# Two transfers of the output projection ahead of the last four modulation and gate rows

**Profile.** The page is one execution under the profiler, slowest core; times in us unless marked ns, Lnnn a source line. Parts: engine busy times, 40 slices in busy tenths (PEclk is TensorE's granted clock), DMA queues, the critical chain, the costliest instruction groups (busy, mean ns, idle before and its releaser), DMA issues.

```text
span 337.4 us, 4196 instructions; the slowest of 8 cores (326.2 to 337.4 us)
## 1 busy us (share of the span) xinstructions
PE 278.5 (83%) x1218; PEld 225.3 (67%) x1218; DVE 256.4 (76%) x340; ACT 178.7 (53%) x270; POOL 4.2 (1%) x9
## 2 busy tenths in 40 slices
PE   0130868789999799599999479989999999999995
PEld 0010757578787577368688367778888888888883
DVE  0688599994989974986888577954879679788783
ACT  1441225374939229637560076585758559468550
POOL 1030000000000000000000000000000000000000
PEclk9999999999999899969999968866888888888887
DMA  4999999991399765199199999983899999999101
GB/s 86 291 259 269 280 263 258 289 323 83 124 286 305 283 162 212 41 342 297 54 200 321 231 321 295 361 301 137 234 310 322 314 340 299 324 327 333 66 0 62
DMA packets 41773, 81.00 MB, mean 240 GB/s; under 512 B 1872, under 2 KB 19480, under 8 KB 40728
## 3 DMA queue, kind: packets, MB, share of 16 engines
q1 hardware_dynamic: 41408, 80.03, 77.2%
q0 software_dynamic: 240, 0.68, 1.1%
q10 hardware_dynamic: 104, 0.03, 0.0%
HBM read 80.22 MB, written 0.52 MB: 239 GB/s over the span
## 4 chain that ended last, share of the span: by engine, by line
PE 42%; DVE 21%; DMA 10%; issue 10%; ACT 10%; SPq 4%; DVEq 1%; ACTq 0%
PE ps L443 13%; PE ps L445 13%; PE ps L447 13%; DMA raw<-in_w_ada 7%; ACT ht_f L865 4%; DMA raw<-in_w_out 3%; DVE lo L1086 3%; DVE acc L1172 3%; DVE acc_k L1100 2%; ACT hi L824 2%; DVE wkv_lo L1139 2%; DVE acc L1184 2%; SPq L402 1%; PE ps L767 1%; ACT ht_hi L869 1%
## 5 line engine op out<-in xcount | busy, mean ns | idle before, releaser
L1086 DVE TENSOR_TENSOR lo<-raw,hi 128x1024 fp32r<-128x1024 f32 x86 | 100.9, 1221 | 11.8 <-ACT hi L824 11.7
L824 ACT ACTIVATE hi<-raw 128x1024 fp32r<-128x1024 f32 x86 | 85.4, 1051 | 19.3 <-DMA raw<-in_w_out 18.2
L443 PE MATMUL ps<-wkv_hi,ht_hi 128*128 128x512 f32 x128 | 43.4, 421 | 20.7 <-DVE ht_lo L1145 20.7
L445 PE MATMUL ps<-wkv_lo,ht_hi 128*128 128x512 f32 x128 | 40.8, 401 | 0.0
L443 PEld LDWEIGHTS ps<-wkv_hi,ht_hi 128*128 128x128 f32 x128 | 22.8, 196 | 26.5 <-issue 23.4
L447 PE MATMUL ps<-wkv_hi,ht_lo 128*128 128x512 f32 x128 | 40.2, 396 | 0.0
L443 PE MATMUL ps<-hi,h_hi 128*128 128x512 f32 x64 | 29.3, 458 | 1.3 <-DVE h_lo L1410 1.3
L445 PEld LDWEIGHTS ps<-wkv_lo,ht_hi 128*128 128x128 f32 x128 | 24.9, 194 | 5.6
L445 PE MATMUL ps<-lo,h_hi 128*128 128x512 f32 x64 | 28.3, 443 | 0.0
L447 PEld LDWEIGHTS ps<-wkv_hi,ht_lo 128*128 128x128 f32 x128 | 24.6, 192 | 5.6
L447 PE MATMUL ps<-hi,h_lo 128*128 128x512 f32 x64 | 28.3, 442 | 0.0
(11 more groups left out here) (180 smaller groups left out, 439.3 us busy)
## 6 DMA issues: line engine op xcount, KB each, us to landing
raw<-in_w_mlp SPq DMA_DIRECT2D x32, 1024.0 KB, 13.8
raw<-in_w_ada SPq DMA_DIRECT2D x32, 512.0 KB, 9.5
raw<-in_w_ada SPq DMA_DIRECT2D x8, 1024.0 KB, 10.8
raw<-in_w_in SPq DMA_DIRECT2D x7, 1024.0 KB, 11.6
wkv_f<-in_w_in SPq DMA_DIRECT2D x8, 512.0 KB, 8.6
stg<-x_later SPq DMA_DIRECT2D x5, 512.0 KB, 8.3
raw<-in_w_out SPq DMA_DIRECT2D x4, 512.0 KB, 10.9
raw<-in_w_out SPq DMA_DIRECT2D x2, 1024.0 KB, 12.2
```

Of the source, the lines that this page charges most:

```text
L443: pe.matmul(b, thi, w, start=first, stop=False)
L445: pe.matmul(b, thi, w, start=False, stop=False)
L824: act.activation(hi_half(n), raw_half(n), ACT.Copy).then_inc(s_whi, 1)
L1086: dve.tensor_tensor(lo_half(n), raw_half(n), hi_half(n).bitcast(F32), ALU.subtract).then_inc(s_wlo, 1)
```

**Starting point.**

| | us |
|---|---|
| time before, median of 3 runs (333.13 to 336.0) | 335.94 |
| time of the profiled execution | 339.22 |
| its span, slowest core (core 6) | 337.4 |
| TensorE busy | 278.5 |
| VectorE busy | 256.4 |
| ScalarE busy | 178.7 |

**Reference program.**

```python
ada = (c_act @ w_ada + b_ada)[:, None, :]
shift1, scale1, gate1, shift2, scale2, gate2 = jnp.split(ada, 6, axis=-1)
h = rms_norm(x, norm1_g) * (1.0 + scale1) + shift1
proj = h @ w_in
...
mixed = jnp.concatenate([attn.astype(x.dtype), ret.astype(x.dtype)], axis=-1) @ w_out
x = x + gate1 * mixed
h = rms_norm(x, norm2_g) * (1.0 + scale2) + shift2
x = x + gate2 * (jnp.square(jax.nn.relu(h @ w_mlp1)) @ w_mlp2)
```

**Change tried.**

`out` 0 and `out` 1 move in the queue ahead of `mod2` 6, `gate` 6, `mod2` 7 and `gate` 7. By the rule of the ring, `mod2` 7 then takes the buffer of `out` 0 and `gate` 7 that of `out` 1, and `out` 2 and 3 take those of `mod2` 6 and `gate` 6. In VectorE's order the splits of `out` 0 and 1 come ahead of the last sums; ScalarE splits the third half ahead of the values of block 7.

```diff
 MIXED = [...
-         ("rg", 0), ("rg", 1), ("mod2", 3), ("gate", 3), ("mod2", 4), ("gate", 4), ("mod2", 5), ("gate", 5), ("mod2", 6),
-         ("gate", 6), ("mod2", 7), ("gate", 7)]
-STREAM = [("mod1", _k) for _k in range(KT)] + WEIGHTS[:1] + MIXED + WEIGHTS[7:]
+         ("rg", 0), ("rg", 1), ("mod2", 3), ("gate", 3), ("mod2", 4), ("gate", 4), ("mod2", 5), ("gate", 5), ("out", 0),
+         ("out", 1), ("mod2", 6), ("gate", 6), ("mod2", 7), ("gate", 7)]
+STREAM = [("mod1", _k) for _k in range(KT)] + WEIGHTS[:1] + MIXED + WEIGHTS[9:]
...
-            for u in WEIGHTS[7:]:
+            for u in WEIGHTS[9:]:
                 load(u)
...
             weight_hi(FIRST_OUT)
             weight_hi(FIRST_OUT + 1)
+            weight_hi(FIRST_OUT + 2)
 
             values(7)
-            weight_hi(FIRST_OUT + 2)
             weight_hi(FIRST_OUT + 3)
...
             keys(6)
-            mod2_row(6)
+            weight_lo(FIRST_OUT)
             dve.wait_ge(s_in, 1)
             dve.tensor_tensor(inn[:, :, :].rearrange("p a b -> p (a b)"), ps[:, B_TURN, :], cst[:, C_DEC:C_DEC + RH * P], ALU.mult).then_inc(s_inn, 1)
+            weight_lo(FIRST_OUT + 1)
+            mod2_row(6)
+            weight_lo(FIRST_OUT + 2)
+
+            keys(7)
+            weight_lo(FIRST_OUT + 3)
             gate_row(6)
             mod2_row(7)
             gate_row(7)
-            weight_lo(FIRST_OUT)
-            weight_lo(FIRST_OUT + 1)
-
-            keys(7)
-            weight_lo(FIRST_OUT + 2)
-            weight_lo(FIRST_OUT + 3)
             dve.wait_ge(s_rgc, 1)
```

**Predicted.** The prediction took the stream of weights to bound the kernel where the change acts. It summed 6.5 us won, all lost, and 4.2 more: 335.94 + 4.2 = 340.1 us, between 336 and 344.5.

**Effect.** The edit cost 4.1% of the run time.

The change made the kernel slower: 348.45 us (median of 4 runs, 346.29 to 351.03) against 335.01 us before (4 runs on the same chip, 333.13 to 336.0), a ratio of 1.0411 with a 95% interval of 1.0313 to 1.0509. Medians and ranges here are of all runs; ratios leave out the slow ones, in which the cores of one die ran at a lower granted clock and took longer. The profiled execution of after took 346.29 us, its slowest core 344.5 us; in both profiles core 6 is the slowest.

The account below looks back on a forecast made before the run.

Parts of the forecast that it names:

- The way and the standstill behind it: Output projection: `mod2` 7 and `gate` 7 wait for buffers freed after block 7, holding `out` 2; 6.5 us won, all lost.
- when `out` 2 lands: Weight queue after its restart: at 317 GB/s plus some 2 us to start, `gate` 7 lands about 204, `out` 2 207.5.
- how long its split and the norm take before `ron`: Ahead of the group norm: 2.00 us of ScalarE splits and about 0.9 of small steps; `ron` at 210.4 instead of 206.23.
- all behind `ron` only shifts: After the norm's output: what follows depends on `ron` and shifts with it, 4.2 us in the sum.
- TensorE's wait for `out` 0 goes: After block 7: `out` 0 and 1 land before it ends, so TensorE's 6.55 us idle goes.
- `mod2` 7 is issued some 4.4 us after block 7, `gate` 7 at 8.9: Output projection begun at 189.6: second half done and `mod2` 7 issued at 194, fourth and `gate` 7 at about 198.5.
- The MLP gives nothing back: MLP: filled by TensorE, 93.42 of 94 us; its weights start later but still ahead of it, so no time returns.
- The strongest way to the other side: Emptied queue brings `gate` 7 and `out` 2 by about 203, `ron` at its old time, 336 us; within 1% given 0.26.

**Why the prediction was wrong.**

The prediction was 340.1 us, in 336 to 344.5; the kernel took 348.45. The way and the standstill behind it were right, the size was not: 4.2 us forecast over the 335.94 us of before known then, 13.4 measured (348.45 against 335.01). Three terms failed: when `out` 2 lands, how long its split and the norm take before `ron` (the normed output of the retention part), and that all behind `ron` only shifts. They were 2.0, 1.9 and 2.3 us too small on core 6, the slowest.

The main cause of the slowdown: `mod2` 7 and `gate` 7 take the buffers of `out` 0 and `out` 1, which TensorE gives back only after block 7 (the last block of keys and values), and the in-order queue stands still behind them, 15.6 and 4.1 us. With just these two rows put into buffers of their own, and everything else as changed, the kernel took 337.04 us, 1.0019 of before (0.9966 to 1.0072), and `ron` started 14.07 us after block 7 instead of 23.19 (medians of the cores). With the kernel before made to hold its queue ahead of `out` 2 until the fourth half of the output projection was used, and nothing else changed, it took 347.04 us, 1.0358 of before.

Point by point, what was forecast and what core 6 showed, counted from the end of block 7:

- TensorE's wait for `out` 0 goes. Right: 6.55 us before, none after.
- `mod2` 7 is issued some 4.4 us after block 7, `gate` 7 at 8.9. Right: 3.7 and 8.3.
- `gate` 7 lands at 14.4 and `out` 2 at 17.9, by an estimate of 2 us to start and 317 GB/s from there. **This term was mis-sized**: 16.2 and 19.9, 2.0 us late. The queue did not come back at that rate. The DMA view of 197 to 216 us has 40 slices of 0.475 us (busy tenths of the DMA engines, and what they moved):

```profile
DMA  0029479986000053799898999999979979999899
GB/s 0 0 52 241 103 276 431 466 362 259 17 0 0 0 43 34 198 181 224 164 216 233 362 388 371 362 345 397 388 293 336 267 224 302 259 345 293 297 289 285
```

  `mod2` 7 alone takes the slices from 198 to 202 us. `gate` 7 is issued at 201.99, its first bytes are in the slice that starts at 203.65, and from 204.6 to 207.5 the engines are 0.7 to 0.9 busy at 164 to 233 GB/s; behind that it is 224 to 397. By the slices (an estimate) 1.5 MB had come since this second restart when the sum of `gate` 7 began, and 2.6 MB when the split of `out` 2 did, where these units are 1 and 2 MB: what stands behind them shared the engines. The Trainium skill, "DMA: Bandwidth & Descriptors", section "Anatomy of one DMA — SWDGE (gpsimd) path", says that DMA engines do not wait on semaphores; the wait is held by the sequencer that issues. The trace agrees: it is the issues on SyncE that come late, `mod2` 7's at 197.45 and `gate` 7's at 201.99, behind waits of 15.6 and 4.1 us for TensorE.
- `ron` starts 2.9 us after the split of `out` 2 begins: 2.00 us of ScalarE's splits and about 0.9 of small steps. **Mis-sized**: 4.8 us (213.60 to 218.38). Behind ScalarE's splits, which end at 215.60, VectorE's split of `out` 2 ends at 215.99, and from the norm's statistics to `ron` it takes 2.48 us, after as before:

```profile
214.76 1.23 DVE L1086 TENSOR_TENSOR lo<-raw,hi 128x1024 fp32r<-128x1024 f32 x1 [1.92 <-ACT hi L824]
215.90 0.88 DVE L1356 BATCH_NORM_STATS2 bn<-ps 128x6 f32<-128x128 f32 x4
```

```profile
203.75 0.89 DVE L1356 BATCH_NORM_STATS2 bn<-ps 128x6 f32<-128x128 f32 x4 [0.17 <-PE ps L702]
```

  The first two lines are after's; the third is before's, where `ron` starts at 206.23. The 0.9 us left the statistics on VectorE out.
- Everything after `ron` just shifts. **This step failed**: 20.19 us from `ron` to the first MLP matmul became 22.48. TensorE had idled 10.69 us for the gate's sum and 4.53 for `ron`, its granted clock was 0.50 (the 1.2 GHz level) from 210 to 220 us and 0.55 in the next 10, and a pair of 512-column matmuls of the output projection (L445) took 1.05 us where the trace before, at a granted clock of 0.81 from 210 to 220 us, has 0.70 in that place:

```profile
226.04 1.05 PE L445 MATMUL ps<-lo,mixr_hi 128*128 128x512 f32 x2
```

```profile
212.04 0.70 PE L445 MATMUL ps<-lo,mixr_hi 128*128 128x512 f32 x2
```

  The Trainium skill, "TensorE: Matmul & The Clock Gate", section "What's actually happening", has an idle array at 1.2 GHz and a busy one at 2.4. The trace agrees, with 0.50 after that idle time and 1.00 from 230 to 240 us. This loss isn't the standstill's alone: with both rows in buffers of their own TensorE still idled 4.32 us for `ron` on the slowest core, the clock was 0.60 from 210 to 220 us, and the same stretch took 22.37 us (median of the cores).
- The MLP gives nothing back. It took 7.34 us less in the traced pair, with the granted clock at 0.97 where before's trace has 0.81; the prediction had taken that trace's MLP as fixed.
- The strongest way to the other side was that the emptied queue brings `out` 2 in early enough that nothing is lost, 336 us. It did not: `ron` came 7.95 us later after block 7, not at its old time.

From block 7 to the MLP core 6 lost 7.95 + 2.29 = 10.2 us where 4.2 were forecast; the medians over the cores give 7.3 + 2.15 = 9.5. The measured ratio stands for 10.5 to 17 us (335.01 times 0.0313 and 0.0509). About 4 us of the median difference of 13.4 are not found between block 7 and the MLP, and in which stage they lie stays open. The traced pair can't show it: the MLP of before ran there at a granted clock of 0.81 and took 7.34 us more than after's at 0.97. That trace of before was long as a whole. Its median core took 335.0 us; in the four of 13 later runs of before in which no core's mean clock was under 0.95 it was 328.6 to 329.7, against 341.2 to 343.0 in the four runs of after.

**What to carry to other kernels.**

In a ring of buffers fed by one in-order queue, moving a transfer forward also changes whose buffer the later ones wait for. List for each unit behind it the use that frees its buffer, and look for one that lies past the stage being sped up: it stops the whole queue, here at 40 GB/s for 10 us where 263 had flowed in the kernel before. Price such a stop with what stands behind it, and not by the standstill alone: here the landing after the restart came 2.0 us later than by the full rate, the split and norm that then stand in the chain took 1.9 us more than counted, and the stretch after TensorE's idle time 2.3 us more, on core 6.

**What the runs showed of the hardware that was not expected.**

TensorE's granted clock in the MLP differed between cores and between executions by 7 to 9 us of time, more than half of what the change cost. The windows of all cores before, from 240 to 326 us (cores 3 to 6), and those of the kernel with both rows in buffers of their own, from 240 to 324 us (cores 5 and 6); each line has the stretch, its us, the busy us of TensorE, its weight load, VectorE, ScalarE and GpSimd with their instructions, the granted clock, the DMA share and GB/s:

```profile
240.00:326.00 86.00, 86.00 (x343) 71.75 (x342) 69.70 (x67) 57.95 (x67) 0.00 (x0) 0.81 0.84 269
...
240.00:326.00 86.00, 76.78 (x346) 61.70 (x344) 68.80 (x68) 54.45 (x62) 0.00 (x0) 0.99 0.78 258
...
240.00:326.00 86.00, 80.89 (x364) 65.07 (x363) 72.32 (x71) 60.78 (x69) 0.00 (x0) 1.00 0.83 278
...
240.00:326.00 86.00, 86.00 (x343) 71.79 (x342) 69.77 (x67) 58.37 (x67) 0.00 (x0) 0.81 0.84 270
```

```profile
240.00:324.00 84.00, 75.82 (x342) 61.10 (x341) 68.25 (x65) 56.87 (x64) 0.00 (x0) 1.00 0.81 265
...
240.00:324.00 84.00, 75.42 (x340) 60.48 (x339) 67.96 (x65) 56.50 (x64) 0.00 (x0) 1.00 0.82 270
```

Six of the eight cores of before ran at 0.81 with TensorE busy all of the time and took 109.5 to 111.0 us from the first MLP matmul to the end; cores 4 and 5 ran at 0.99 and 1.00 and took 102.0 and 101.9. In the traces of the other four kernels the medians are 103.0 to 104.2 us.

Mean clocks of whole runs differ too, and in pairs of cores. In nine of the 13 later runs of before two or four cores had a mean granted clock of 0.884 to 0.907, always whole pairs (0 and 1, 2 and 3, 4 and 5, or 6 and 7), and the others had 0.949 or more; in the other four no core was under 0.95. With both rows in buffers of their own five of ten runs had such pairs. Among the runs without them, four of either kernel, before took 333.14 to 336.21 us and the kernel with the two buffers 335.11 to 335.44, so their equal times are not an effect of this clock. What sets the lower clock was not tried.
